# Moving four modulation groups to the first router, and giving odd experts six fixed weight places

### What does this kernel compute?

```python
mod_lat = (silu_c @ ada_w[l] + ada_b[l])[:, None, :]
mod_ctx = (silu_cc @ ada_w[l] + ada_b[l])[None, None, :]
sh1, sc1, g1, sh2, sc2, g2 = jnp.split(mod_lat, 6, axis=-1)
h_lat = modulate(x_lat, norm_ffn_g[l], sh2, sc2)
for e in range(N_EXPERTS):
    y = y + comb[:, e:e + 1] * ((jax.nn.silu(h @ w1[e]) * (h @ w3[e])) @ w2[e])
```

### What was edited?

- Four of the second layer's 12 modulation groups move to the place of the eight filler products in front of the first router: two of the four around the first projections, and both at the end of the neighbourhood attention. ScalarE copies them out behind the router's own copies.
- Turning and adding up that modulation moves from the router's end to the end of the first mixture.
- The modulation matrix is laid out beforehand so that each block is one contiguous 8 KB run a partition, where it was eight runs of 1 KB.
- In the first mixture odd experts always use the six places outside the ring and even experts the ring's six slots. The loops of TensorE and of the DMA queue take two experts a turn.

```diff
+            "ada_blocks": modulation_blocks(inputs["ada_w_2"]),
-        GAP_MODS = 4
+        GAP_MODS = 2
+        LATE_MODS = ("score", "score", "outp", "outp")
             for c in range(lo, hi):
-                add(((0, KC, 256), k_cols(dr["ada_w_2"][layer], 256 * c, 256)))
+                add(((0, KC, 256), dr["ada_blocks"][layer, c].rearrange("p (k n) -> p k n", k=KC)))
...
             add(((0, KC, 256), k_cols(dr["even_w_out_2"][0], 256 * c, 256)))
+        modulation_weights(1, 24 - 2 * len(LATE_MODS), 26 - 2 * len(LATE_MODS))
+        stream.append("ahead")
+        modulation_weights(1, 26 - 2 * len(LATE_MODS), 24)
         stream.append("moe")
...
-                if c in (1, 3):
-                    modulation("score")
...
-                if i == PAIRS:
-                    for _ in range(NEAR_MODS):
-                        modulation()
...
-                at_work(8 if l == 0 else 3)
+                if l == 0:
+                    late = []
+                    for f in LATE_MODS:
+                        modulation(f)
+                        late.append((f, use[f]))
+                    mark["late_mods"] = late
+                else:
+                    at_work(3)
...
-                if l == 0:
-                    modulation_turned(1)
...
+                def weights_of(i, odd, c):
+                    if odd:
+                        pe.wait_ge(ahead_loaded[c], 16 + 16 * i)
                         return ahead_of[c].rearrange("p (k n) -> p k n", k=4)
                     r = (n0 + c) % RING
+                    pe.wait_ge(ring_loaded[r], landed[n0 + c] + 16 * i)
...
+                with pe.Fori(1, EXPERTS // 2 - 1) as i:
+                    gate(i, 1)
+                    up(i, 1)
+                    act_turned(i, 0)
+                    rows_turned(i + 1, 0)
+                    output(i, 0)
+                    gate(i + 1, 0)
+                    up(i + 1, 0)
+                    act_turned(i, 1)
+                    rows_turned(i + 1, 1)
+                    output(i, 1)
...
             experts(0)
+            modulation_turned(1)
             at_work(6)
...
+                if l == 0:
+                    for f, filling in mark["late_mods"]:
+                        modulation_out(f, filling)
+                    use["score"] += 2
...
             experts(0)
+            modulation_sum(1)
+            modulation(1)
             mix(0)
...
+                with sp.Fori(2, EXPERTS // 2) as i:
+                    for c in range(4):
+                        used_by(c, i - 1, 0)
+                        load_even(c, 2 * i)
+                    for c in (4, 5):
+                        used_by(c, i - 2, 1)
+                        load_odd(c, 2 * i - 1)
+                    for c in range(4):
+                        used_by(c, i - 1, 1)
+                        load_odd(c, 2 * i + 1)
+                    for c in (4, 5):
+                        used_by(c, i - 1, 0)
+                        load_even(c, 2 * i)
```

More of the change, by code:

```diff
@@ L100 @@
 ADA_ROWS = DEPTH * 6 * KC
-INPUTS = ["w_in", "mla_w_uq", "mla_w_ukv", "diff_lambda", "w_out", "rel_bias", "ada_w_2", "even_w_in_2", "even_w_out_2",
+INPUTS = ["w_in", "mla_w_uq", "mla_w_ukv", "diff_lambda", "w_out", "rel_bias", "even_w_in_2", "even_w_out_2",
           "na_rpb_2", "mlstm_gate_b_2", "odd_w_in_2", "odd_w_out_2", "router_w_2", "router_b_2", "exp_w1_2", "exp_w3_2"]
@@ L119, in output_blocks, with modulation_blocks @@
     return np.ascontiguousarray(a.transpose(0, 1, 2, 4, 3, 5)).reshape(DEPTH, EXPERTS, 2, P, SLOT)
+def modulation_blocks(a):
+    a = np.asarray(a).reshape(DEPTH, KC, P, 24, 256)
+    return np.ascontiguousarray(a.transpose(0, 3, 2, 1, 4)).reshape(DEPTH, 24, P, SLOT)
 def laid_out(inputs):
@@ L333, in build @@
         i_row, f_row, s_row, c_row, m_row = (row_store[0:36, k, :] for k in range(5))
-        ada_in = row_store[0:2 * 6 * KC, 0:DEPTH, :].rearrange("r l (q p) -> r l q p", q=4)
+        ada_in = row_store[0:2 * 6 * KC, 0, :].rearrange("r (q p) -> r q p", q=4)
         col = t3(4, 2, 36)
@@ L540, in build @@
             add(((0, KC, 256), k_cols(ew, 256 * c, 256)))
-            if c < 2:
-                modulation_weights(1, 4 + 2 * c, 6 + 2 * c)
         add(*[((c, KC, 16, 32), k_cols(ew, 3072, 16)) for c in (0, 16)])
@@ L546, in build @@
             add(((0, KC, 256), k_cols(ew, 1536 + 256 * c, 256)))
-        modulation_weights(1, 2 * GAP_MODS, 12)
         for c in range(4, 6):
             add(((0, KC, 256), k_cols(ew, 1536 + 256 * c, 256)))
-        modulation_weights(1, 12, 24)
+        modulation_weights(1, 2 * GAP_MODS, 24 - 2 * len(LATE_MODS))
         for c in range(4):
             add(((0, KC, 256), k_cols(dr["even_w_out_2"][0], 256 * c, 256)))
-        LAST_OUT = [1, 1, 0, 0, -1, -1]
+        modulation_weights(1, 24 - 2 * len(LATE_MODS), 26 - 2 * len(LATE_MODS))
+        stream.append("ahead")
+        modulation_weights(1, 26 - 2 * len(LATE_MODS), 24)
         stream.append("moe")
@@ L604, in build @@
                         blocks.append((ring[:, r, :], ring_loaded[r], level[r]))
-            elif e == "early":
+            elif e in ("early", "ahead"):
                 continue
@@ L609, in build @@
                     landed[n + j] = level[(n + j) % RING] + 16
-                    level[(n + j) % RING] += 16 * (EXPERTS - 1 + LAST_OUT[j])
+                    level[(n + j) % RING] += 16 * (EXPERTS // 2)
                 n += RING * EXPERTS
@@ L623, in build @@
         PAIRS = 3 * NAH // 2
-        NEAR_MODS = 6 - GAP_MODS
         FIRST = EXPERTS * CAP[0]
@@ L631, in build, with up_filled, act_filled @@
         moe = {}
+        def up_filled(e):
+            return 1 + 2 * e if isinstance(e, int) and e < 2 else 2 * e
+        def act_filled(e):
+            return 2 + 2 * e if isinstance(e, int) and e in (0, EXPERTS - 1) else 3 + 2 * e
         TOKEN_BLOCKS = (2, 3, 0, 1)
@@ L862, in modulation_turned @@
                 b = claim("outp")
-                pe.transpose(b[:, 0:12 * KC], ada_in[:, l, 0, :], ident[0:12 * KC, 0:12 * KC]).then_inc(filled["outp"], 1)
+                pe.transpose(b[:, 0:12 * KC], ada_in[:, 0, :], ident[0:12 * KC, 0:12 * KC]).then_inc(filled["outp"], 1)
             norm(h1, S)(0, 4)
@@ L1513, in experts @@
                 mark["h_tok", l] = use["proj"]
-                if l == 0:
-                    modulation_turned(1)
-                else:
+                if l == 1:
                     for t in range(NB):
@@ L1544, in experts @@
                 p0, s0, t0, o0, n0 = m["proj"], m["score"], m["turn"], m["outp"], m["slot"]
-                m["ends"] = [("proj", p0 + 1, 1)] * 2 + [("score", s0 + 1, 2)] * 2 + [("outp", o0 + 2, 2)] * 2
+                m["ends"] = [("proj", p0 + 1, 1)] * 2 + [("score", s0, 2)] * 2 + [("outp", o0 + 2, 2)] * 2
                 for c, (f, v, per) in enumerate(m["ends"]):
[L1548 to L1556, removed]
+                    slot_end[n0 + RING * (EXPERTS - 1) + c] = (filled[f], v + per * (EXPERTS - 2))
+                def weights_of(i, odd, c):
+                    if odd:
+                        pe.wait_ge(ahead_loaded[c], 16 + 16 * i)
                         return ahead_of[c].rearrange("p (k n) -> p k n", k=4)
                     r = (n0 + c) % RING
-                    first = isinstance(e, int) and e == 0
-                    pe.wait_ge(ring_loaded[r], landed[n0 + c] if first else landed[n0 + c] - 16 + 16 * e)
+                    pe.wait_ge(ring_loaded[r], landed[n0 + c] + 16 * i)
                     return slot_view(r, 4, FF)
@@ L1576, in first_rows, with rows_turned @@
                         last.then_inc(filled["turn"], 1)
-                def rows_turned(e):
-                    pe.wait_ge(x_loaded, 16 * e)
+                def rows_turned(i, odd):
+                    pe.wait_ge(x_loaded, 16 * odd + 32 * i)
                     for q in range(2):
@@ L1589, in rows_turned, with hidden @@
                         last.then_inc(filled["turn"], 1)
-                def hidden(e, f, c, ahead=False):
+                def hidden(i, odd, f, c):
                     b = bank[f][m[f] % 2]
                     for q in range(2):
-                        w = weights_of(e, c + q, ahead)
+                        w = weights_of(i, odd, c + q)
                         for k in range(4):
@@ L1606, in act_of, with gate, up, act_turned @@
                     return lambda p0, lo, ns: act_t[:, k % 2, 64 * (k // 2):64 * (k // 2) + 64]
[L1608 to L1614, removed]
+                def gate(i, odd):
+                    pe.wait_ge(drained["turn"], t0 + 2 + 2 * odd + 4 * i)
+                    pe.wait_ge(drained["proj"], p0 + odd + 2 * i)
+                    hidden(i, odd, "proj", 0)
+                def up(i, odd):
+                    pe.wait_ge(drained["score"], s0 - 1 + 2 * odd + 4 * i)
+                    hidden(i, odd, "score", 2)
+                def act_turned(i, odd):
```

(116 more changed lines are left out.)

### What does the profiler show before the change?

One profiled execution on the slowest core, in us unless ns is written; L12 is line 12 of the kernel. 1 busy time (PEld: TensorE's weight loads), 2 busy tenths in 40 slices (PEclk: granted clock), 3 DMA queues, 4 the chain that ended last, 5 costly groups with the idle time before them and its releaser, 6 DMA issues.

```text
span 1508.0 us, 26873 instructions
## 1 busy us (share of the span) xinstructions
PE 1431.7 (95%) x11343; PEld 1020.3 (68%) x11343; DVE 556.8 (37%) x1362; ACT 340.3 (23%) x782; POOL 124.9 (8%) x186
## 2 busy tenths in 40 slices
PE   7999999999899999999989999999699998999997
PEld 5887678876646667464368999998475676555554
DVE  1715415154444276173151111111356823333323
ACT  2322312224321232271140010000242313011010
POOL 0310100101410000220020000000200001000000
PEclk9999999999999999999999999999899999999999
DMA  9473944739966301677237999999592065999996
GB/s 301 143 245 102 293 136 128 224 112 295 288 192 201 111 28 48 206 233 273 89 153 284 347 394 393 400 400 410 188 377 83 19 223 186 379 397 392 390 400 269
DMA packets 174845, 367.02 MB, mean 243 GB/s; under 512 B 20797, under 2 KB 139320, under 8 KB 150048
## 3 DMA queue, kind: packets, MB, share of 16 engines
q1 hardware_dynamic: 157568, 323.30, 60.0%
q0 software_dynamic: 11216, 32.49, 6.7%
q10 hardware_dynamic: 5968, 9.92, 1.8%
HBM read 345.26 MB, written 20.40 MB: 242 GB/s over the span
## 4 chain that ended last, share of the span: by engine, by line
PE 83%; DVE 6%; DMA 6%; ACT 3%; issue 1%; POOL 0%; SPq 0%; ACTq 0%; DVEq 0%
PE ps_proj L685 29%; PE ps_proj L1360 8%; PE ps_score L1360 8%; PE ps_outp L1360 8%; PE ps_outp L685 8%; DMA ring<-in_exp_w 3%; PE ps_outp L1283 3%; DMA arena<-in_exp_w 2%; PE ps_outp L1456 2%; PE ps_proj L804 1%; PE ps_turn L831 1%; PE ps_turn L685 1%; PE ps_score L854 1%; PE ps_proj L1194 1%; PE ps_score L1283 1%
## 5 line engine op out<-in xcount | busy, mean ns | idle before, releaser
L685 PE MATMUL ps_proj<-h_t,ring 128*128 128x256 f32 (+1 forms) x1184 | 325.3, 432 | 8.8 <-DVE h_t L2454 4.0
L685 PEld LDWEIGHTS ps_proj<-h_t,ring 128*128 128x128 f32 x1184 | 225.2, 193 | 100.8 <-issue 72.0
L1360 PE MATMUL ps_score<-ring,arena 128*32 128x384 f32 (+2 forms) x1600 | 103.0, 383 | 2.9 <-DMA ring<-in_exp_w 2.8
L685 PE MATMUL ps_proj<-ring,h_t 128*128 128x256 f32 x448 | 100.1, 381 | 0.0
L1360 PEld LDWEIGHTS ps_score<-ring,arena 128*32 128x32 f32 (+1 forms) x1600 | 89.4, 113 | 15.7 <-issue 8.2
L1360 PE MATMUL ps_proj<-ring,arena 128*32 128x384 f32 (+2 forms) x1568 | 97.5, 380 | 1.5 <-DVE arena L2988 1.4
L1360 PEld LDWEIGHTS ps_proj<-ring,arena 128*32 128x32 f32 (+1 forms) x1568 | 89.6, 112 | 10.4 <-issue 2.3
L685 PEld LDWEIGHTS ps_proj<-ring,h_t 128*128 128x128 f32 x448 | 84.3, 190 | 14.1 <-issue 3.2
L1780 ACT ACTIVATE arena<-ps_proj 128x512 f32<-128x512 f32 (+3 forms) x62 | 34.9, 567 | 235.3 <-PE ps_proj L685 227.6
L1360 PE MATMUL ps_outp<-ring,arena 128*32 128x384 f32 (+2 forms) x1200 | 81.2, 423 | 1.3 <-DVE arena L3000 1.3
L1360 PEld LDWEIGHTS ps_outp<-ring,arena 128*32 128x32 f32 x1200 | 62.3, 110 | 14.9 <-DVE arena L3000 1.8
(11 more groups left out here) (417 smaller groups left out, 1960.4 us busy)
## 6 DMA issues: line engine op xcount, KB each, us to landing
ring<-in_exp_w SPq DMA_DIRECT2D x78, 1024.0 KB, 10.5
ring<-in_ada_w SPq DMA_DIRECT2D x48, 1024.0 KB, 6.5
ring<-in_output_blocks SPq DMA_DIRECT2D x42, 1024.0 KB, 10.8
ring<-in_w_in SPq DMA_DIRECT2D x30, 1024.0 KB, 6.8
arena<-in_exp_w SPq DMA_DIRECT2D x25, 1024.0 KB, 20.9
ring<-in_even_w_in SPq DMA_DIRECT2D x12, 1024.0 KB, 7.3
ring<-in_w_out SPq DMA_DIRECT2D x8, 1024.0 KB, 9.6
arena<-in_output_blocks SPq DMA_DIRECT2D x8, 1024.0 KB, 30.6
```

The costliest lines, as they stand in the source:

```text
L685: last = pe.matmul(out, w, a, start=(i == 0), stop=(i == len(pairs) - 1))
L1360: last = pe.matmul(b[p0:p0 + pn, c0:c0 + wn], x_of(p0, lo, pn), w(w0, wn), start=first and p0 not in strip[:i], stop=done and p0 not in st ...
```

### What were the times without the change?

| what | value |
|---|---|
| median of three runs | 1509.75 us |
| profiled execution, its time | 1509.61 us |
| its span in the trace | 1508.0 us |
| granted TensorE clock, mean | 0.986 |
| PE (TensorE matmul) busy | 1431.7 us, 95% |
| VectorE / ScalarE / GpSimd busy | 37% / 23% / 8% |
| HBM traffic | 242 GB/s over the span |
| chain that ended last | PE 83%, DVE 6%, DMA 6%, ACT 3% |
| DMA issues of `ada_w` (48 of 1024 KB) | 6.5 us to landing, median |

### What did the forecast say?

TensorE was taken to bound the kernel at both ends of the move. 7.4 us saved, less 1.0 for late weights and 1.3 behind the router, made 5.1 us gained: 1504.6 us, between 1501.5 and 1509.

### What happened to the run time?

The edit saved 0.57% of the run time.

The changed kernel takes 1500.70 us (median of 6 runs, 1498.56 to 1503.91) beside 1509.63 us (6 runs, 1508.44 to 1511.52): ratio 0.9943, 95% interval 0.9932 to 0.9954, so 8.9 us faster. The profiled execution took 1499.19 us, its span is 1497.6 us, the granted clock 0.987.

The account below looks back on a forecast made before the run.

Parts of the forecast that it names:

- the term for the mixture: In the first mixture: TensorE is busy 100 of 100 us and no wait names a DMA, so the gain is nothing.
- The groups at their old places: First projections and neighbourhood attention: TensorE runs almost without a gap, so removing the groups saves about 7.4 us.
- contiguous modulation blocks save no wait: Loads of the modulation matrix: laying each block out contiguously removes no wait, so no gain was counted.
- late weights cost 1.0 us: Before the router: the last two blocks reuse slots freed near 752, so the router starts about 1 us later.
- ScalarE's extra copies: Behind the router: the filler needs score banks that ScalarE empties later, so a product starts some 1.3 us later.
- the places remove no wait: In the mixture: the second set of places gives loads more time, but there is no wait to remove.
- The DMA traffic was called full: In the mixture: queues already full, DMA share 1.02 at 397 GB/s; losing a few per cent would give about 1514 us.

### Why was the prediction right on the move and wrong on the mixture?

The forecast was 1504.6 us, 5.1 us faster, in a range of 1501.5 to 1509; the kernel took 1500.7, 8.9 us faster. The direction was right, and the size of what happens up to the first mixture too. The step that failed is the term for the mixture, put at nothing: the mixture itself gains 3.1 us (284.04 to 280.96 us). Without that the kernel would have stood near 1503.8 us, inside the range.

**The main cause.** Two gains add up: about 5 us in front of the first mixture, from moving the groups, and 3.1 us inside it. The second needs two things at once, a shorter order of products and places that keep the loads ahead. In the traces the mixture took 284.04 us before, 285.04 with the new order alone, 283.74 with the groups moved and the new places but the old order, and 280.96 with all of it. In kernel times, with only the groups moved it was 0.998 of the time before (3.0 us less), with only the mixture changed 0.9976 (3.6 us), and with both 0.994 on a second chip (9.1 us) and 0.9943 in the first timing. That both together bring more than 3.0 and 3.6 fits the 0.9 us that the mixture lost when only the groups were moved (284.92 us); the rest lies within the intervals. The two terms of the traces make 8.1 of the 8.9 us; the measured interval is 6.9 to 10.3.

**The groups at their old places: right.** It was said that taking them out saves 7.4 us. The normalisation in front of the router started at 745.26, 743.99 and 744.12 us in the three profiled kernels without the move, and at 736.43, 737.11, 736.21, 736.53 and 737.29 in the five with it: 7.7 us earlier in the mean. That contiguous modulation blocks save no wait was also right as far as the traces go: up to the normalisation in front of the router no list of TensorE's waits names a load, before or after, and the work in front of the first place of a moved group starts at 423.22 us before and 423.41 after.

**The router: right in sum by luck, not in its parts.** It was said that late weights cost 1.0 us and ScalarE's extra copies 1.3. The weights did come late (waits of 0.83 and 2.74 us), but that cost only 0.2, because the router's products had been held back by ScalarE anyway and now ran in 1.90 us instead of 4.40. The copies cost about 0.8 us. Another 1.6 us, for which the forecast has no term, came from the products that pick the first expert's rows: 10.6 us instead of 9.0, at a granted clock of 0.70 where before it was 0.83. Busy time by stretch, before and after (clock, DMA share and GB/s at the end):

```profile
775.00:785.00 10.00, 9.35 (x79) 9.18 (x81) 5.89 (x28) 0.00 (x0) 3.93 (x4) 0.83 0.34 138
767.00:778.00 11.00, 10.35 (x68) 10.19 (x71) 5.30 (x24) 2.48 (x3) 6.79 (x9) 0.70 0.64 254
```

These are means of stretches that ran in part at the lower of the two levels: from 769 to 772 us after it was 0.50, which is 1.2 GHz. Ahead of these products TensorE had waited 1.67 and 2.39 us, before 0.69 and 2.39. From the normalisation to the first expert it is 41.5 us instead of 39.0, so 2.5 against the 2.3 that were predicted; the five traces with the move have 41.5 to 42.3, and in some the lowered clock lies on the router's products (3.22 us at 0.57 with only the groups moved). In sum the first expert starts 5.0 us earlier (783.4 in the mean of three, 778.5 of five), against 5.1.

**The mixture: wrong.** The argument was that TensorE is busy all the time, the list of waits names no DMA, so there is nothing to remove. It missed two things.

First, a busy engine can still lose time. The diff also puts the up products directly behind the gate products, with the transposes of the last expert's result after both. Where full-width transposes follow products on 32 columns, the next work starts later: from gate to next work it takes 5.39 us with transposes and 5.16 us with up products. The load of the transposes' weights starts after a pause of 0.20 us, that of the up weights without one. An expert takes 17.14 us instead of 17.40. With a single one of three transposes put back between gate and up it takes 17.43 us. The Trainium skill, TensorEngine Tiling (Array Packing), Key Properties, says that a change of the tiling mode, unlike a change of tile, drains the engine; the trace agrees, at 0.23 us here. That it is a drain and nothing else was not shown.

Second, the loads were nearer to their limit than their waits told. They need about 17.8 us an expert (7.08 MB at 398 GB/s), more than TensorE's 17.40, and a mixture of 16 experts lived on the blocks loaded ahead. With the new order alone, on the six ring slots, that lead was gone after expert 8, the next six experts took 17.79 us each, and the kernel took 1.001 of the time before. With the groups alone moved it was gone from expert 12 on, three experts took 17.83 us each, and 1.3 us were given back there. The six places for odd experts hold a second expert's blocks, so that the loads stay off the path to the end: every expert in the loop of the changed kernel takes 17.14 us, and with the old order put back every one takes 17.40. So the judgment that the places remove no wait was all but true of the trace before (0.6 us of waits, in the last loop expert) and false of the changed kernel: they remove the waits that the two other gains would have made. The DMA traffic was called full at 397 GB/s, and rightly; that this was already a shortfall could have been worked out from the bytes of an expert, and that last loop expert showed it: 17.81 us instead of 17.40 at a granted clock of 1.00, with the 0.6 us of waits for DMA in the list of the weight loads and none in that of the products.

The Trainium skill, DMA: Bandwidth & Descriptors, Where 436 GB/s comes from, puts a limit of some 358 GB/s on transfers between HBM and SBUF, half of what it gives for the stack that two cores share. This kernel runs on one core and moved 399 GB/s over 100 us, so the measurement decides. By the page's figure an expert's 7.08 MB would take 19.8 us, an estimate, and the mixture would have been limited by its loads from the start.

**What is open.** The remaining 0.8 us of the gain lies within the spread. That the order is worth its 3 us in the kernel's time, with places and groups kept, rests on the traces: 0.9951 with the old order and 0.994 with the new one, measured on two chips, do not tell them apart. By the times alone the groups and the places with the old order already bring 7.4 us. Such times spread: with one transpose put back the kernel took 1504.39 us, with all three 1501.04, though the mixture differs by 0.7 us in the traces. The layout of the modulation blocks was not run by itself.

### What carries over to other kernels?

When engine and loads are both near their limit, compare their paces per unit of work (bytes over the measured rate, start to start of the products), not only their waits: a buffer hides a shortfall until it is empty, and then any gain elsewhere is given back. A faster order and deeper buffers may each be worth little or nothing alone and pay together. Inside a stretch that is 100% busy, compare start to start across each change of product shape; busy time counts the stretched products as work.

### What did the runs show of the hardware that was not expected?

- Waits for loads can be missing from the list of the products. In the kernel with only the groups moved, 96 gate products took 5.82 instead of 5.46 us, and only the list of the weight loads named the DMA: 1.7 us in three experts that took 1.3 us longer.
- Between the profiled executions the part behind the first mixture differs by more than either gain: from the first product behind it to the end it took 436.9 us with the old order, 438.7 us in the changed kernel and 445.0 us with the mixture alone, with almost the same code there. The granted clock from 1090 to 1300 us differs too: 1.00 with the old order, 0.96 and then 0.95 with the mixture alone. That is why the mixture was judged by its own stretch and the kernels by many runs.
- The late groups' third copy on ScalarE waited 6.15 us for the store of an earlier one. It shows nowhere in the end: GpSimd begins to scatter the routed rows at 772.24 us, 7.9 us earlier than before (780.15).
